# A tuned decoder layer: the first two gate/up weight tiles interleaved as seven-product tiles, with T sums read from the transposes' banks

### What is the reference?

```python
def reference(x, ...):
    h = x
    n = rmsnorm(h, ln1_g[l])
    proj = n @ w_in[l]                      # 1024 x 1536
    ...                                     # pooling mixer, RG-LRU mixer
    h = h + mix @ w_out[l]                  # 1024 x 1024
    n2 = rmsnorm(h, ln2_g[l])
    h = h + (jax.nn.silu(n2 @ w_ffn_gate[l]) * (n2 @ w_ffn_up[l])) @ w_ffn_down[l]
    return rmsnorm(h, lnf_g)
```

### What does the change do?

Tile 0 becomes a seven-product tile too, and tiles 0 and 1 are interleaved product by product: M1 of tile 0, M1 of tile 1, M2, M2, M3, M3, M6, M6, M7, M7, M5, M5, M4, M4. The transposes of the last two token tiles stand behind the two M1 products. For the last four token tiles ACT no longer copies the first transpose bank out; DVE subtracts straight from the two PSUM banks to make the T sums and `nT_lo`, and the next transposes wait for these DVE operations. DVE in place of POOL splits entries 4 to 13 (the ten weight blocks behind M1 and M2 of the two tiles). In `transposes` the argument n is TT (8) plus the token tile. Scratch tiles get other addresses. At the kernel's start, the projection's three passes are reordered (hi·hi, lo·hi, hi·lo), the unit `(1, 0)` does its eight `lo` passes last, and two ACT and DVE copies change places.

```diff
+        FIRST = ("M1", "M2", "M3", "M6", "M7", "M5", "M4")
...
+            return psum[(4, 2, 6)[c] + f] if f < 2 else psum[3 * (f % 2) + c]
...
+            def t_first(i):
+                m = 4 + i
+                dve.wait_ge(xT_ok, 2 * (TT + m) + 1)
+                dve.wait_ge(nlo_a_ok, i + 1)
+                dve.tensor_tensor(raw[0][:, :, cols(i)], bank_of(0), raw[0][:, :, cols(i)], ALU.subtract).then_inc(t_ok, 1)
+                dve.wait_ge(raw_ok, raw_count(m, 1))
+                dve.tensor_tensor(raw[0][:, :, cols(m)], raw[1][:, :, cols(m)], bank_of(0), ALU.subtract).then_inc(t_ok, 1)
+
+            def t_second(i):
+                m = 4 + i
+                dve.wait_ge(n_hi_ok, norm_hi_count(m, 1))
+                dve.wait_ge(t_ok, t_count("T3", i))
+                dve.tensor_tensor(raw[1][:, :, cols(m)], bank_of(1), raw[0][:, :, cols(i)], ALU.subtract).then_inc(t_ok, 1)
+
+            def nT_lo_c(m):
+                dve.wait_ge(n_hi_ok, norm_hi_count(m, 1))
+                dve.tensor_tensor(nT_lo[:, KH:KT, cols(m)], bank_of(1), f32(nT_hi[:, KH:KT, cols(m)]), ALU.subtract)\
+                    .then_inc(nlo_c_ok, 1)
...
+            for m in range(TT):
+                add_projection(2 * TT + 2 * m)
+                if m >= 1:
+                    norm_rsqrt(NB + 2 + m, TT + m - 1, TT + m)
+                    normalise(TT + m - 1)
+                add_projection(2 * TT + 2 * m + 1)
+                if 2 <= m < 6:
+                    nT_lo_b(m - 2)
+                if m >= 6:
+                    t_first(m - 6)
+                second_variance(m)
+                if m >= 6:
+                    t_second(m - 6)
+                if m == 6:
+                    nT_lo_c(4)
+                if m in (2, 4):
+                    weight_sums(m // 4, ("S1",))
+                if m in (3, 5):
+                    weight_sums(m // 5, ("S4",))
+            norm_rsqrt(NB + 2 + TT, 2 * TT - 1, 2 * TT)
+            normalise(2 * TT - 1)
+            split_entry(4)
+            nT_lo_c(5)
+            t_first(2)
+            t_second(2)
+            nT_lo_c(6)
+            t4_sum(0)
+            t_first(3)
+            t_second(3)
+            nT_lo_c(7)
+            split_entry(5)
+            t4_sum(1)
+            split_entry(6)
...
+                    if n > TT + 4:
+                        if b == 0:
+                            pe.wait_ge(t_ok, t_count("T3", n - 1 - TT - 4))
+                        else:
+                            pe.wait_ge(nlo_c_ok, n - TT - 4)
...
+                    if (c, i) == (0, 0) and n == 0:
+                        pe.wait_ge(n_lo_ok, x_count(i, k))
+                    pe.matmul(bank, hi_[:, k], n_hi, start=(n == 0), stop=False)
...
+                        pe.matmul(bank, lo_[:, k], n_hi, start=False, stop=False)
...
-                    pe.matmul(pj[u % 4][:], hi_[:, k], n_lo, start=(n == 0), stop=False)
-                    pe.matmul(pj[u % 4][:], lo_[:, k], n_hi, start=False, stop=False)
-                    ins = pe.matmul(pj[u % 4][:], hi_[:, k], n_hi, start=False, stop=(n == KT - 1))
+                    ins = pe.matmul(bank, hi_[:, k], n_lo, start=False, stop=(not late and n == KT - 1))
...
-            for t in range(2):
-                if t == 1:
-                    gate_up_product(1, "M1")
...
-                            if n == 1:
-                                transposes(2 * TT - 2, xs2)
-                            if n == 3:
-                                transposes(2 * TT - 1, xs2)
...
+            gate_up_product(0, "M1")
+            transposes(2 * TT - 2, xs2)
+            gate_up_product(1, "M1")
+            transposes(2 * TT - 1, xs2)
+            for pr in FIRST[1:]:
+                for f in range(2):
+                    gate_up_product(f, pr)
```

More of the change, by code:

```diff
@@ L106, in hymba_pool_rglru_block @@
         wo_hi[2] = wo_hi[0]
-        wo_lo3 = [at("wo_lo3_0", 192.25, [P, 2, 512], F32R), at("wo_lo3_1", 108, [P, 2, 512], F32R)]
+        wo_lo3 = at("wo_lo3", 192.25, [P, 2, 512], F32R)
+        wo_lo3_end = [at(f"wo_lo3_end{k}", 66 + 8 * k, [P, 512], F32R) for k in range(2)]
         y0_lo = at("y0_lo", 152.25, [P, GT, S], F32R)
@@ L137, in hymba_pool_rglru_block, with wsum, m1, u2 @@
         e_lo = [at(f"e_lo{n}", 138 + 4 * n, [P, KH, P], F32R) for n in range(4)]
-        wsum = {name: at(f"wsum_{name}", 196.25 + 2 * j, [P, KH, P]) for j, name in enumerate(("S1", "S2", "S4"))}
         def blk(j):
             return 34 + 4 * j if j < 4 else 66 + 4 * (j - 4)
-        m1 = at("m1", blk(0), [P, HALF])
-        u2 = at("u2", blk(1), [P, HALF])
-        u3 = at("u3", blk(2), [P, HALF])
+        wsum_rest = {name: at(f"wsum_{name}", 196.25 + 2 * j, [P, KH, P]) for j, name in enumerate(("S1", "S2", "S4"))}
+        wsum_0 = {name: at(f"wsum0_{name}", blk(j), [P, KH, P]) for name, j in (("S1", 5), ("S2", 1), ("S4", 2))}
+        wsum_1 = {"S1": wsum_rest["S1"], "S2": at("wsum1_S2", blk(7), [P, KH, P]), "S4": at("wsum1_S4", blk(3), [P, KH, P])}
+        def wsum(f):
+            return (wsum_0, wsum_1)[f] if f < 2 else wsum_rest
+        m1_1, u2_1, u3_1 = (at(name, blk(j), [P, HALF]) for name, j in (("m1_1", 6), ("u2_1", 7), ("u3_1", 5)))
+        m1_rest, u2_rest, u3_rest = (at(name, blk(j), [P, HALF]) for name, j in (("m1", 0), ("u2", 1), ("u3", 2)))
+        def m1(f):
+            return m1_1 if f == 1 else m1_rest
+        def u2(f):
+            return u2_1 if f == 1 else u2_rest
+        def u3(f):
+            return u3_1 if f == 1 else u3_rest
         hid = [[at("hid00", 116, [P, HALF]), at("hid01", 118, [P, HALF])],
@@ L357, in wo_low @@
         def wo_low(q, k):
-            return wo_lo3[k // 2][:, k % 2] if q == 3 else wo_lo[q % 2][:, k]
+            if q == 3:
+                return wo_lo3[:, k] if k < 2 else wo_lo3_end[k - 2][:]
+            return wo_lo[q % 2][:, k]
         t2 = t2b[:]
@@ L368, in hymba_pool_rglru_block @@
         OPENS = ("M1", "M6", "M5")
[L370 to L374, removed]
+        FIRST = ("M1", "M2", "M3", "M6", "M7", "M5", "M4")
         def entry(f, pr):
-            return 4 + 7 * (f - 1) + products(f).index(pr)
-        NE = 4 + 7 * (FT - 1)
+            return 2 * FIRST.index(pr) + f if f < 2 else 7 * f + PRODUCTS.index(pr)
+        NE = 7 * FT
         def gu_count(f):
             return 32 * (f // 2 + 1) - 16 * (f % 2)
-        ENTRIES = [(0, a) for a in ("A11", "A12", "A21", "A22")] \
-            + [(f, A_OF[pr]) for f in range(1, FT) for pr in products(f)]
+        ENTRIES = [(f, A_OF[pr]) for pr in FIRST for f in range(2)] \
+            + [(f, A_OF[pr]) for f in range(2, FT) for pr in PRODUCTS]
         T_HI = [(t, g) for t in ("T2", "T3", "T1", "T4") for g in range(2)]
         def done(n):
-            return n + 2 if n < 4 else 1 if n == 4 else n + 1
+            return n + 1
         def slot(n):
-            return 2 if n == 4 else (n - 5) % RING
+            return (n - 4) % RING
         def hi_of(n):
@@ L416, in chain_bank, with closes, t_count, raw_count @@
         def chain_bank(f, c):
-            return psum[(4 if f == 1 else 3 * (f % 2)) + c]
+            return psum[(4, 2, 6)[c] + f] if f < 2 else psum[3 * (f % 2) + c]
         def product_bank(f, pr):
-            return psum[M7_BANK] if f == 1 and pr in ("M7", "M4") else chain_bank(f, CHAIN[pr])
+            return psum[f] if f < 2 and pr == "M3" else chain_bank(f, CHAIN[pr])
         def opens(f, pr):
-            return pr in OPENS or (f == 1 and pr == "M7")
+            return pr in OPENS or (f < 2 and pr == "M3")
+        def closes(f, pr):
+            return pr in ("M2", "M4", "M3") or (f < 2 and pr == "M5")
+        T_ORDER = [("T1", 0), ("T3", 0), ("T2", 0), ("T1", 1), ("T3", 1), ("T2", 1), ("T1", 2), ("T3", 2), ("T2", 2),
+                   ("T4", 0), ("T1", 3), ("T3", 3), ("T2", 3), ("T4", 1)]
+        def t_count(name, i):
+            return T_ORDER.index((name, i)) + 1
+        def raw_count(m, b):
+            return 2 * m + b + 1 if m < 4 else 8 + m - 3
+        def norm_hi_count(m, b):
+            return 2 * TT + 2 * m + b + 1 if m < 4 else 2 * TT + 8 + m - 3
         NSTEP = 7 * NP
@@ L721, in split_entry @@
                 pool.wait_ge(r_hi_ok, n + 1)
+                if n == 14:
+                    pool.wait_ge(r_lo_ok, 14)
                 f, name = ENTRIES[n]
@@ L734, in _ @@
                     add_lru_squares(3)
-            for m in range(TT):
-                if m == 6:
-                    split_entry(4)
+            for m in range(4):
                 nT_lo_a(m)
-                if 1 <= m <= 4:
+                if m >= 1:
                     split_entry(m - 1)
-            for n in range(5, NE):
+            split_entry(3)
+            for n in range(14, NE):
                 split_entry(n)
@@ L770, in nT_hi_part @@
                 for b in range(2):
+                    if n >= TT + 4 and b == 0:
+                        continue
                     act.wait_ge(xT_ok, 2 * n + b + 1)
@@ L814, in _ @@
```

(259 more changed lines are left out.)

130 lines of the change are left out of this document (31 added, 99 removed).

### Where does the old version spend its time?

How to read it: one execution, slowest core, us unless ns; L and a number is a source line. 1 busy time by engine, 2 the same in 40 slices (tenths; PEclk the granted TensorE clock), 3 DMA queues, 4 the chain that set the end, 5 groups by cost and what they waited for, 6 DMA issues and landing times.

```text
span 894.5 us, 11037 instructions
## 1 busy us (share of the span) xinstructions
PE 882.7 (99%) x3980; PEld 725.7 (81%) x3980; DVE 613.7 (69%) x848; ACT 396.1 (44%) x654; POOL 273.6 (31%) x209
## 2 busy tenths in 40 slices
PE   7999999999999999999999999999999999999997
PEld 6877788888888888888888888888888888888886
DVE  5778996655679856556565664656638975787667
ACT  6689733533565323332233332333234444454456
POOL 0000032733345655545554555555540000000000
PEclk9999999999999999999999999999999999999999
DMA  9033011132020423223232332413239933333324
GB/s 322 9 96 93 24 48 48 47 118 71 1 72 0 150 75 130 83 95 136 88 130 74 102 130 69 156 56 121 95 107 377 398 104 96 95 96 99 101 83 188
DMA packets 94318, 98.01 MB, mean 110 GB/s; under 512 B 5764, under 2 KB 63672, under 8 KB 94264
## 3 DMA queue, kind: packets, MB, share of 16 engines
q1 hardware_dynamic: 83736, 78.16, 26.1%
q10 hardware_dynamic: 10528, 19.15, 7.1%
HBM read 70.81 MB, written 24.38 MB: 106 GB/s over the span
## 4 chain that ended last, share of the span: by engine, by line
PE 98%; DVE 1%; DMA 0%; ACT 0%; issue 0%; DVEq 0%; ACTq 0%
PE bank L2112 23%; PE bank L2113 23%; PE bank L2114 23%; PE bank L2000 5%; PE bank L2002 5%; PE bank L2001 5%; PE bank L1944 3%; PE bank L1945 3%; PE bank L1946 3%; PE bank L2021 1%; PE bank L1978 1%; PE bank L1957 1%; DMA h<-in_x 0%; PE bank L1966 0%; DVE nT_lo L1308 0%
## 5 line engine op out<-in xcount | busy, mean ns | idle before, releaser
L723 POOL TENSOR_TENSOR r_lo<-gu_raw,r_hi 128x512 fp32r<-128x512 f32 x84 | 115.7, 1378 | 83.4 <-ACT r_hi L1023 83.3
L723 POOL TENSOR_TENSOR r_lo<-wsum_S,r_hi 128x512 fp32r<-128x512 f32 x63 | 98.1, 1558 | 109.6 <-ACT r_hi L1023 109.6
L2112 PE MATMUL bank<-T_hi,r_lo 128*128 128x512 f32 x336 | 130.8, 389 | 0.0
L2114 PE MATMUL bank<-T_hi,r_hi 128*128 128x512 f32 x336 | 130.7, 389 | 0.0
L2113 PE MATMUL bank<-T_lo,r_hi 128*128 128x512 f32 x336 | 130.7, 389 | 0.0
L2113 PE MATMUL bank<-d_lo,h_hi 128*128 128x512 f32 (+1 forms) x312 | 120.5, 386 | 0.0
L2114 PE MATMUL bank<-d_hi,h_hi 128*128 128x512 f32 (+1 forms) x312 | 120.5, 386 | 0.0
L2112 PE MATMUL bank<-d_hi,h_lo 128*128 128x512 f32 (+1 forms) x312 | 120.5, 386 | 0.0
L1023 ACT CAST r_hi<-gu_raw 128x512 fp32r<-128x512 f32 x84 | 52.2, 621 | 143.6 <-PE bank L2114 143.6
L2112 PE MATMUL bank<-nT_hi,r_lo 128*128 128x512 f32 x252 | 98.0, 389 | 0.0
L2113 PE MATMUL bank<-nT_lo,r_hi 128*128 128x512 f32 x252 | 98.0, 389 | 0.0
(11 more groups left out here) (247 smaller groups left out, 1637.5 us busy)
## 6 DMA issues: line engine op xcount, KB each, us to landing
h_raw<-hid_ops ACTq DMA_DIRECT2D x72, 256.0 KB, 2.6
gu_raw<-in_w_ffn_gate SPq DMA_DIRECT2D x22, 512.0 KB, 3.7
gu_raw<-in_w_ffn_up SPq DMA_DIRECT2D x22, 512.0 KB, 4.8
hid_ops<-hid SPq DMA_DIRECT2D x44, 256.0 KB, 2.3
dn<-in_w_ffn_down SPq DMA_DIRECT2D x44, 256.0 KB, 9.8
hid_ops<-hsum_S SPq DMA_DIRECT2D x33, 256.0 KB, 2.6
w_raw<-in_w_in SPq DMA_DIRECT2D x11, 512.0 KB, 4.5
h<-in_x SPq DMA_DIRECT2D x8, 512.0 KB, 6.6
```

The source lines that it names most:

```text
L723: pool.tensor_tensor(lo_of(n)[:], a_block(f, name), f32(hi_of(n)[:]), ALU.subtract)\
L2112: pe.matmul(bank, s_lo, m_hi, start=(opens and j == 0), stop=False, skip_group_check=True)
L2114: ins = pe.matmul(bank, s_hi, m_hi, start=False, stop=(closes and j == n - 1), skip_group_check=True)
```

### How long did it take before?

| | |
|---|---|
| median of 3 runs | 896.58 us (896.5 to 896.87) |
| profiled execution's own time | 896.3 us |
| span in the trace | 894.5 us |
| PE busy | 882.7 us (99%) |
| PEld busy | 725.7 us (81%) |
| DVE busy | 613.7 us (69%) |
| ACT busy | 396.1 us (44%) |
| POOL busy | 273.6 us (31%) |
| PE's granted clock | 0.999 of full |
| chain that ended last | PE 98%, DVE 1% |

### What happened to the run time?

Run time went up by 0.51%.

The changed kernel takes 901.36 us (median of 4 runs, 900.51 to 902.22) against 896.6 us: ratio 1.0051, 95% interval 1.0037 to 1.0064, slower by 4.8 us where no change was forecast.

What follows compares the result with a forecast made beforehand. PE, busy for 99% of the span, was taken to bound the kernel; -3.2 us of gains and +3.4 us of new waits for DVE sum to +0.2 us, forecast as no change: 896.7 us, range 894.4 to 898.4.

Steps and rivals of the forecast that it cites:

- A block product of about 2.75 us goes, and the start gives 0.5: Tiles 0 and 1 take 14 block products for 8 + 7; reordered first projection saves 0.4 plus perhaps 0.1; gains 3.2 us.
- The transposes of the second-to-last token tile will wait about 3 us for DVE: Second bank of token tile 6 waits for nT_lo_c(5), ending near 261.6; PE ready at 258.5: stall about 3 us.
- The forecast's rival: DVE chain two microseconds ahead, POOL no longer lengthening its operations: only about 1 us lost, 894.4 us; no chance stated.
- The transposes of the tile before lose perhaps 0.4 us: Transposes of token tile 5 wait for DVE in the same way, losing perhaps 0.4 us.
- A new wait of PE lengthens the end one for one: PE, without waits from 210 to 300 us, bounds the kernel, so any new wait adds just its length.
- Behind that stage everything is 2 to 4 us ahead of its product: After the last transposes, T2, the splits and the loads come 2 to 4 us before their products.

### Why was the prediction wrong?

The forecast was no change: 3.2 us of gains against 3.4 us of new waits of PE for DVE. The changed kernel is 4.8 us slower. Two steps failed: that a wait costs its own length and no more, and that behind the stage of the transposes nothing waits. In the profiled execution, the slowest of the four, the new waits at the transposes cost 1.2 us more than forecast, the lower clock behind the longest of them 2.5 and two later waits 2.1, while the gains are 0.2 us larger.

- *A block product of about 2.75 us goes, and the start gives 0.5.* Right. PE has 12 matmuls fewer, at 0.23 us from start to start. From the first projection's start to the transposes of token tile 4, at 244 us, the changed kernel is 0.63 us shorter.
- *The transposes of the second-to-last token tile will wait about 3 us for DVE.* Right: 3.02 us. Its mechanism is the order of DVE's program: the operation that reads the bank out stands behind the last token tile's norm and a weight split, and the bank can't be filled again until then. Before, ACT's copies freed the banks, and PE did not wait. With this operation moved ahead of the norm and the split moved back, the wait fell to 0.38 us and the kernel to 898.2 us. The forecast's rival, that DVE would run 2 us ahead because POOL no longer lengthens its operations, did not come: POOL did nothing from 254 to 270 us, and the operation still ended at 261.7 us, where the forecast had 261.6.
- *The transposes of the tile before lose perhaps 0.4 us.* The wait is 0.79 us and the loss 1.04: mis-sized by 0.6 us.
- *A new wait of PE lengthens the end one for one.* This step failed. Behind the 3 us of idleness PE's granted clock stood at 0.50, and the next block product took 5.25 us in place of 2.78: 2.5 us more in the profiled execution. It was tested by itself: with 12 matmuls of no use put into the wait, DVE being as late as ever, the clock stayed at 1.00, the same product took 2.84 us, and the time fell from 901.36 to 899.76 us. So in the medians the clock costs about 1.6 us. The Trainium skill, page "TensorE: Matmul & The Clock Gate", section "Part 1: The HAM clock gate", says that the array runs at half clock unless recent activity has released it; this case's trace agrees, with 0.50 behind the wait and 1.00 when the wait was filled.
- *Behind that stage everything is 2 to 4 us ahead of its product.* This failed too. M7 of tile 0 waited 0.4 us for its second sum (0.54 us lost), which stood behind the T splits and weight splits on DVE; that is read from the trace alone. M3 of tile 2 waited 1.4 us (1.57 us lost): DVE idled 3.7 us for a sum of tile 2 while hidden operations of tiles 0 and 1 stood behind that sum in its program, and then ran them when tile 2's own were wanted. The prediction took durations but did not walk the DVE program to that point. Two other DVE operations on the way took 1.8 us each, too, where most of their size take 0.68. With that sum of tile 2 moved behind the hidden operations the wait was gone and the time was 899.29 us.

The main cause of the slowdown, then, is that PE now waits for DVE in four places, at two sets of transposes, M7 of tile 0 and M3 of tile 2, 5.6 us in all (3.8, 0.4 and 1.4), because each result it needs stands behind other work in DVE's program, and that the longest of these waits also halves the clock for the product behind it. Runs that moved DVE's operations cut the longest wait to 0.38 us and took the one at M3 of tile 2 away; the causes of the two short ones are read from the trace alone. With both groups of DVE operations reordered, and the work as it was, the kernel takes 897.05 us, ratio 1.0005 (0.9995 to 1.0014) to the kernel before. What stays open is whether the gain of about 3.4 us can be had in full: with both moves the transposes still lose 2.6 us and two products 1.3 us more, and no kernel without these waits was tried.

### What carries over to other kernels?

When a buffer is handed from an engine that has time (ACT here) to one that is busy (DVE), walk the busy engine's program in order up to the instruction that frees it: what counts is what stands ahead of it there, not how long it takes. Price an idle gap of PE of some 3 us at more than its length, because the products behind it can run at half the clock: here 3.0 us of wait cost 3.6 and then up to another 2.5. When two tiles are interleaved on PE, carry the same interleaving to the engines that finish them, or one tile's sums can stand ahead of another's operations that are ready.

### What did the runs show of the hardware?

The length of the lower clock behind the same wait is not fixed, and neither is the time: from 260 to 268 us the clock was 0.72, 0.50, 0.50 and 0.57 in the changed kernel, while with only one DVE sum of tile 2 moved, an operation that comes after this stage, it read as follows behind a wait of 3.01 us. The product behind the wait took 5.25 us in the one and 4.39 in the other.
```profile
260.00:262.00 2.00, 0.00 (x0) 0.00 (x0) 2.00 (x3) 0.00 (x0) 0.00 (x0) 1.00 0.00 0
262.00:264.00 2.00, 1.82 (x7) 1.61 (x8) 1.07 (x3) 0.97 (x2) 0.00 (x0) 0.63 0.00 0
264.00:266.00 2.00, 2.00 (x6) 1.54 (x5) 1.90 (x4) 0.10 (x1) 0.00 (x0) 0.51 0.00 0
266.00:268.00 2.00, 2.00 (x14) 1.73 (x14) 1.20 (x2) 0.59 (x1) 0.00 (x0) 1.00 0.00 0
```
Runs of these two kernels spread over 1.7 and 3.1 us, those of the kernel before over 1.0 us. But the kernel with both groups of DVE operations moved, which has no such wait, spread over 1.8 us, so the spread alone does not show the clock. The start differs as well: in the profiled executions of the changed kernel and its four variants, which have the same start, the first projection began between 11.06 and 11.76 us.
